# A pooled-mixer and state-space encoder block: u in one plain fp32 product by quarters, v from pooled x, squares from x rows, tables on VectorE

## The diff under test

u: the transposed x, scaled by the gain in place, is multiplied by the raw weights in plain fp32, in four quarters of 256 channels (two weight tiles each) and four blocks of 128 positions. The first quarter goes with the x tiles as they come; the others are computed block by block, with the small products of a state round in between, one round to each quarter. v: the rows of the 80 near positions are first multiplied by the pooling matrices (scaled by the token's factor), which gives pooled x for each of the four windows, and this is multiplied by w_in for 64 tokens; the pooling product on v falls away. The token's mean square comes from the rows of x, four more tiles of 1 MB (with the 80 near rows, 0.6 MB, besides), squared and summed by ScalarE. All tables and the C coefficients are built on VectorE, before round 0 and within each round; GpSimd keeps only one product at the end. The out tiles 8 to 15 (the pooling half) come ahead of the glu tiles, beside the last state round. H_hi, H_lo and the split weights are gone from SBUF; the places are laid out anew.

```diff
...
-    t = [("u", half, kq) for half in range(2) for kq in range(4)]
-    t += [("v", half, kq) for half in range(2) for kq in range(4)]
-    t += [("glu", 0, 0), ("pool", 0, 0), ("glu", 1, 0)] + [("glu", half, 1) for half in range(2)]
-    t += [("out", kt, 0) for kt in (*range(8, 16), *range(8))]
+    t = [("u", 0, 0)] + [("v", half, kq) for half in range(2) for kq in range(4)] + [("pool", 0, 0), ("u", 0, 1)]
+    t += [("rows", b, 0) for b in range(4)]
+    t += [("u", r, h) for r in (1, 2, 3) for h in range(2)]
+    t += [("out", kt, 0) for kt in range(8, 16)]
+    t += [("glu", half, kq) for kq in range(2) for half in range(2)]
+    t += [("out", kt, 0) for kt in range(8)]
...
+V_DONE = AT["v", 1, 3]
+U_RESIDENT = [n for n in range(TILES) if STREAM[n][0] == "u" and STREAM[n][1]]
+PE_ORDER = [n for n in range(TILES) if STREAM[n][0] != "rows"]
+USED_COUNT = {n: k + 1 for k, n in enumerate(n for n in PE_ORDER if n not in U_RESIDENT)}
+RAW_SLOT = [0, 1, 2, 3, 4, 5, 6, 7, 8, 9, 10, 0, 1, 2, 3, 4, 5, 6, 7, 8, 9, 0, 1, 2, 3, 10, 4, 5, 6, 7, 18, 8, 9, 11,
+            12, 13, 14, 0, 15, 16, 1, 2, 3, 10, 4, 5, 6, 17, 7, 18, 19]
+SLOTS = 20
+while len(RAW_SLOT) < TILES:
+    RAW_SLOT.append(RAW_SLOT[-SLOTS])
+FREED_BY = {11: "x", 12: "x", 13: "x", 14: "x", 15: "Z", 16: "Z", 17: "own", 18: "b u", 19: "C"}
+GFIN_AT = 60
...
+        place(0, 31, ("xp", 0))
+        place(V_DONE, 3, ("PLt", 0))
+        place(AT["pool", 0, 0], 3, ("jpool", 0))
+        place(AT["u", 0, 1], 11, ("lamTr", 0))
+        place(AT["u", 0, 1], 17, ("lamTi", 0))
+        n = AT["u", 1, 0]
+        place(n, 5, ("ut", 0))
+        place_bu(0, (n, 9), (n, 9), (n, 9), (n, 9))
+        place(n, 19, ("Z", 0))
+        for r in range(1, ROUNDS):
+            n = AT["u", r, 1]
+            first = r == 1
+            place(n, 1 if first else 13, ("C", r - 1))
+            place(n, 3 if first else 5, ("ut", r))
+            place(n, 11 if first else 19, ("lamTr", r))
+            place(n, 17 if first else 23, ("lamTi", r))
+            place_bu(r, *(((n, 21 if first else 27),) * 4))
+            place(*((AT["u", r + 1, 0], 6) if r < 3 else (AT["out", 8, 0], 3)), ("Z", r))
+        place(AT["glu", 1, 0], 3, ("C", 3))
+        place(AT["glu", 0, 1], 3, ("jglu", 0))
+        place(AT["glu", 1, 1], 3, ("jglu", 1))
...
-            eng.wait_ge(w_used, n + 1)
+            if STREAM[n][0] == "rows":
+                eng.wait_ge(rows_sq, STREAM[n][1] + 1)
+            elif n in U_RESIDENT:
+                eng.wait_ge(u_used, STREAM[n][1])
+            else:
+                eng.wait_ge(w_used, USED_COUNT[n])
...
-                if n == LATE_IN_XG:
-                    wait_tile(sp, V_DONE - 1)
-                elif RAW_BEFORE[n] is not None:
+                slot = RAW_SLOT[n]
+                if RAW_BEFORE[n] is not None:
                     wait_tile(sp, RAW_BEFORE[n])
-                elif RAW_SLOT[n] in RAW_AFTER:
-                    wait_tile(sp, RAW_AFTER[RAW_SLOT[n]])
-                    sp.wait_ge(xg_rdy, 1)
-                elif RAW_SLOT[n] in RAW_AFTER_SSM:
-                    wait_emptied(sp, LAST_C)
-                sp.dma_start(raw[RAW_SLOT[n]][:, :], weights[n]).then_inc(raw_full[RAW_SLOT[n]], 16)
+                elif FREED_BY.get(slot) == "x":
+                    wait_tile(sp, AT["u", 3, 1])
+                elif FREED_BY.get(slot) == "Z":
+                    wait_aux(sp, ("Z", ROUNDS - 1))
+                elif FREED_BY.get(slot) == "own":
+                    sp.wait_ge(s_rdy, 2 * ROUNDS)
+                elif FREED_BY.get(slot) == "b u":
+                    wait_aux(sp, ("bu", ROUNDS - 1))
+                elif FREED_BY.get(slot) == "C":
+                    wait_aux(sp, ("C", ROUNDS - 1))
+                src = x_rows[STREAM[n][1]] if STREAM[n][0] == "rows" else weights[weight_tiles(n)]
+                sp.dma_start(raw[slot][:, :], src).then_inc(raw_full[slot], 16)
             def load_x(q):
-                sp.dma_start(xs[:, 4 * q:4 * q + 4, :], xT[q]).then_inc(x_full[q], 16)
+                sp.dma_start(X[:, 4 * q:4 * q + 4, :], xT[q]).then_inc(x_full[q], 16)
             sp.dma_start(cs[:, :], small).then_inc(cs_full, 16)
+            load_x(0)
             load(0)
-            for k, full in ((0, x_first_full), (2, x_full[0])):
-                sp.dma_start(xs[:, k:k + 2, :], xT[0, :, k:k + 2]).then_inc(full, 16)
-            load(1)
             load_x(1)
+            sp.dma_start(near[:, :], x_near).then_inc(xn_full, 16)
+            for n in range(1, AT["u", 0, 1]):
+                load(n)
             load_x(2)
-            load(2)
+            load(AT["u", 0, 1])
             load_x(3)
+            sp.dma_start(c_in[:, :, :, :], c_raw_in).then_inc(c_full, 16)
+            sp.dma_start(res_row[:, :, :], x_own).then_inc(xo_full, 16)
+            for b in range(4):
+                load(AT["rows", b, 0])
+            sp.wait_ge(cf_rdy, 2)
             sp.dma_start(bb[:, :], blocks).then_inc(bb_full, 16)
-            load(3)
-            sp.wait_ge(h_lo, KT)
-            sp.wait_ge(squared, KT)
-            sp.dma_start(c_in[:, :, :, :], c_raw_in).then_inc(c_full, 16)
-            for n in range(4, TILES):
+            for n in range(AT["rows", 3, 0] + 1, TILES):
...
+                elif kind == "rows":
+                    n = AT["rows", r, 0]
+                    act.wait_ge(raw_full[RAW_SLOT[n]], 16 * RAW_USE[n])
+                    nc.scalar.activation(raw[RAW_SLOT[n]][:, :], raw[RAW_SLOT[n]][:, :], ACT.Square,
+                                         accum_out=vtok[:, r:r + 1]).then_inc(rows_sq, 1)
                 elif kind == "root":
...
-            lo(1)
-            add_squares(1, 4)
-            lo(2)
-            add_squares(4, 8)
-            add_squares(8, KT)
-            gp.wait_ge(factor_rdy, 1)
-            gp.wait_ge(c_full, 16)
-            output_products(nc.gpsimd, step, settle)
-            lo(4)
-            gp.wait_ge(powers_rdy, 1)
-            for r in range(1, ROUNDS):
-                wait_aux(gp, ("lamTi", r - 1))
-                lam_table(nc.gpsimd, step, settle, lam_tmp[1], r)
-                if r == 1:
-                    output_blocks(nc.gpsimd, gp, step, settle)
-                else:
-                    gp.wait_ge(s_rdy, 2 * (r - 1))
-                    phase_table(nc.gpsimd, step, settle, ph_tmp[1], RK * r, RK)
...
+            parameters_after_phase(near_root)
+            power_chain(nc.vector, step, settle)
+            small_dve("lam", 0)
+            small_dve("ph", 0)
+            dve.wait_ge(c_full, 16)
...
+            output_products(nc.vector, step, settle)
+            dve.wait_ge(xp_done, 8)
+            output_blocks(nc.vector, dve, step, settle)
+            small_dve("pmx", 0)
+            wait_tile(dve, V_DONE)
+            step(nc.vector.memset(rho_t[:, :, 0:1], 0.0))
+            for k in range(2):
+                ins = nc.vector.memset(U[0:OWN, k, U_INDEX[3], :], 0.0)
+            ins.then_inc(u_cleared, 1)
             token_mean()
-            last_of_table()
             token_rstd()
-            dve.wait_ge(squared, KT)
-            dve.wait_ge(h_lo, KT)
-            nc.vector.memset(U[0:OWN, U_INDEX[3], :], 0.0).then_inc(u_cleared, 1)
-            last_powers()
-            phase_table(nc.vector, step, settle, ph_tmp[0], 0, 2 * RK)
-            dve.wait_ge(ph_rdy, 1)
-            lo(5)
-            small_dve("xg", 0)
-            small_dve("skip", 0)
-            small_dve("rot", 0)
-            small_dve("front", 0)
-            lo(6)
-            dve.wait_ge(cf_rdy, 2)
-            small_dve("own", 0)
-            small_dve("rot", 1)
-            lo(7)
-            small_dve("front", 1)
-            for n in (7, 8):
-                for kind, r in dves.get(n, ()):
-                    small_dve(kind, r)
+            for r in range(ROUNDS):
+                small_dve("skip", r)
+                small_dve("rot", r)
+                small_dve("front", r)
+                small_dve("own", r)
+                if r < ROUNDS - 1:
+                    small_dve("lam", r + 1)
+                if r < ROUNDS - 1:
+                    small_dve("ph", r + 1)
+                small_dve("y", r)
+            small_dve("sgx", 0)
+            small_dve("sgx", 1)
+            small_dve("gated", 0)
+            small_dve("gated", 1)
+            small_dve("res", 0)
+            small_dve("res", 1)
+            small_dve("h2", 0)
+            small_dve("h2", 1)
+            small_dve("rms", 0)
+            small_dve("rstd2", 0)
+            for i in range(FB):
...
-                if kind == "u":
-                    hi, lo = w_hi[HI_SLOT[n]], w_lo[RAW_SLOT[n]]
-                    for s in range(4):
-                        kt = 4 * b + s
-                        if n == 0 and s < 3:
-                            pe.wait_ge(lo_part, s + 1)
-                        elif n == 0:
-                            wait_weights(pe, n)
-                        if a == 0:
```

(138 more changed lines are left out.)

582 lines of the change are left out of this document (228 added, 354 removed).

## The computation

```python
h = rms_norm(x, norm_mix)
u, v = split(h @ w_in)                       # 1024 channels each
lam_bar = exp(lam * exp(log_step)); b_bar = ((lam_bar - 1) / lam) * b
states = associative_scan(lam_bar, einsum(u, b_bar))       # over positions
g = gelu(Re(C states) + D u);  y_ssm = g * sigmoid(g @ w_glu + b_glu)
pooled = windowed_mean(v, (2, 4, 8, 16)) - v               # trailing windows, causal
y_pool = (pooled @ w_pool + b_pool) * pool_scale
x = x + concat([y_ssm, y_pool]) @ w_out
h = rms_norm(x, norm_ffn)
x = x + (silu(h @ w_gate) * (h @ w_up)) @ w_down
return rms_norm(x, norm_final)
```

## Baseline

| | us |
|---|---|
| three runs | 695.06, 702.51, 694.85 |
| median | 695.06 |
| the profiled execution's own time | 687.77 |
| its span on the slowest core | 686.2 |
| spans of all cores | 675.9 to 686.2 |
| busy: TensorE, VectorE, ScalarE, GpSimd | 480.6, 197.5, 77.5, 138.4 |
| share of the chain of waits in SyncE's queue | 54% |

### One profiled run, no edit

One profiled execution on the slowest core, in us unless ns is written; L12 is line 12 of the kernel. 1 busy time (PEld: TensorE's weight loads), 2 busy tenths in 40 slices (PEclk: granted clock), 3 DMA queues, 4 the chain that ended last, 5 costly groups with the idle time before them and its releaser, 6 DMA issues.

```text
span 686.2 us, 8082 instructions; the slowest of 8 cores (675.9 to 686.2 us)
## 1 busy us (share of the span) xinstructions
PE 480.6 (70%) x3080; PEld 284.4 (41%) x3080; DVE 197.5 (29%) x355; ACT 77.5 (11%) x124; POOL 138.4 (20%) x151
## 2 busy tenths in 40 slices
PE   1980869989998998667565666666665656666563
PEld 1870657867553634442333333242423233232321
DVE  4898987798388202000000000000000000000001
ACT  4560140211310201100000000000000000000002
POOL 0594739798850000000000000000000000000000
PEclk9995786999999999999999999999999999999998
DMA  8902010446996999999999999999999999999981
GB/s 250 329 26 82 11 62 1 184 123 182 273 332 191 288 327 335 351 350 343 317 347 343 346 342 326 344 344 347 343 340 339 333 347 342 340 336 341 344 298 42
DMA packets 26117, 185.97 MB, mean 271 GB/s; under 512 B 2912, under 2 KB 2912, under 8 KB 3936
## 3 DMA queue, kind: packets, MB, share of 16 engines
q1 hardware_dynamic: 26080, 185.46, 80.9%
HBM read 184.93 MB, written 0.52 MB: 270 GB/s over the span
## 4 chain that ended last, share of the span: by engine, by line
SPq 54%; DVE 13%; DMA 12%; PE 11%; issue 5%; POOL 4%; ACT 1%; DVEq 0%; POOLq 0%; ACTq 0%
SPq L432 53%; DMA raw<-weights 10%; PE ps L1356 2%; PE ps L1343 2%; PE ps L1266 2%; DMA xs<-xT 2%; POOL lam L663 1%; PE ps L1344 1%; PE ps L1345 1%; DVE lam_tmp_dve L652 1%; POOL lam L651 1%; DVE par L784 1%; DVE ZZ L780 1%; DVE par L780 1%; DVE par L789 1%
## 5 line engine op out<-in xcount | busy, mean ns | idle before, releaser
L1223 PE MATMUL ps<-raw,H 128*64 128x256 f32 x1408 | 171.4, 384 | 101.4 <-DMA raw<-weights 101.4
L1223 PEld LDWEIGHTS ps<-raw,H 128*64 128x64 f32 x1408 | 111.0, 136 | 164.7 <-issue 141.8
L1223 PE MATMUL ps<-raw,F 128*64 128x512 f32 x352 | 86.4, 609 | 46.4 <-DMA raw<-weights 46.4
L1147 DVE SCALAR_TENSOR_TENSOR fr<-ps,fin,sl 128x256 f32<-128x256 f32 x11 | 5.3, 483 | 377.1 <-PE ps L1223 377.1
L765 POOL TENSOR_TENSOR gres<-res_row,gfin 128x512 f32<-128x512 f32 x1 | 1.3, 1272 | 477.4 <-DVE res_row L1204 477.4
L1343 PE MATMUL ps<-w_hi,H_hi 128*128 128x512 f32 x128 | 56.2, 439 | 35.5 <-DVE w_lo L794 20.0
L1223 PEld LDWEIGHTS ps<-raw,F 128*64 128x64 f32 x352 | 25.3, 137 | 96.0 <-issue 96.0
L1344 PE MATMUL ps<-w_lo,H_hi 128*128 128x512 f32 x128 | 53.8, 420 | 0.0
L1345 PE MATMUL ps<-w_hi,H_lo 128*128 128x512 f32 x128 | 53.4, 417 | 0.0
L1343 PEld LDWEIGHTS ps<-w_hi,H_hi 128*128 128x128 f32 x128 | 26.1, 204 | 42.4 <-issue 36.5
L1356 PE MATMUL ps<-raw,xg 128*80 128x512 f32 x64 | 31.6, 623 | 0.0
(11 more groups left out here) (175 smaller groups left out, 443.5 us busy)
## 6 DMA issues: line engine op xcount, KB each, us to landing
raw<-weights SPq DMA_DIRECT2D x169, 1024.0 KB, 33.5
xs<-xT SPq DMA_DIRECT2D x3, 1024.0 KB, 18.4
bb<-blocks SPq DMA_DIRECT2D x1, 1536.0 KB, 27.5
xs<-xT SPq DMA_DIRECT2D x2, 512.0 KB, 10.8
c_in<-c_in SPq DMA_DIRECT2D x1, 512.0 KB, 4.0
x_rows<-x_own SPq DMA_DIRECT2D x1, 512.0 KB, 14.4
gfin<-norm_final SPq DMA_DIRECT2D x2, 256.0 KB, 15.3
out_rows<-res_row SPq DMA_DIRECT2D x2, 256.0 KB, 2.2
```

The lines of the kernel that those rows point to most:

```text
L1223: ins = mm(ps[OWN * h:OWN * h + OWN, bank, at_:at_ + n], stationary, moving[:, n * h:n * h + n], start=first, stop=last)
```

## Expected

The weight stream was taken to set the end once x is released: 236 + 437 + 15 = 688 us of span, plus 9 to the median, about 697; predicted 696 us, 8 in 10 between 666 and 720.

## Measured

Change in run time: +4.0%.

The changed kernel takes 719.86 us (median of four runs, 719.45 to 720.46) where the kernel before took 694.95 (four runs, 688.68 to 702.51); the ratio is 1.0405, with a 95% interval of 1.0323 to 1.0488. It is 4% slower. The forecast was 696 us. In some executions of a kernel the cores of one die show a lower granted clock than the others and end some per cent later; there the cores of the other die are compared.

The account below looks back on a forecast made before the run.

Parts of the forecast that it names:

- the weight stream sets the end: Whole kernel: the end depends only on how many weight tiles remain when places stop being short, at x's release.
- the release comes at 236 us: Last quarter of u: x is released near 236 us, from a first Z near 100 us and some 47 us a round.
- 142 tiles at 3.08 us and a tail of 15 us remain then, 452 us: Stream after x's release: 31 of 173 tiles are in; the other 142 take 437 us, plus a 15 us tail.
- a quarter of u takes 31 us of TensorE: u products on TensorE: plain fp32 takes 0.49 us for 256 columns, so 31 us a quarter.
- the 12 us of small products: State rounds on TensorE: the small products add about 12 us a round, making 43 us with a quarter of u.
- u in three fp32r terms had cost TensorE 163 us: u before the change: three fp32r terms of 0.43 us for 512 columns, 163 us for all of u.
- the chain through VectorE sets the round, with 47 us: State rounds: Z, sum in front, own states, next lam table, transposes and bu form a chain of some 47 us.
- the first Z comes near 100 us: Start of the state rounds: the first Z product near 100 us, with parameters and first tables fitting ahead of quarter 1.
- the short times of VectorE come back once GpSimd is idle: VectorE tables: 0.69 us for 512 elements, 0.18 rather than 0.68 us a parameter step, about 11.5 us a lam table.
- the four tiles of x rows cost 12 us by their bytes: Weight stream: the four added tiles of x rows cost 12 us of the 437 us for the remaining tiles.
- The median was put 9 us above the span: Measured time: the median run stood 9 us above the span before, so a span of 688 gives about 697 us.
- strongest way to the slower side: VectorE chain and transposes longer than counted: 57 us a round, release at 270 us, end at 731 us; slower by over 2% 0.22.

## Looking back

### Why the prediction was wrong

The main cause of the 4%: the changed kernel keeps x, and with it the places for weight tiles, until the last quarter of u is done, and puts three state rounds of 47 to 53 us each ahead of that point. Each round holds two chains of about one length, TensorE's products and the table and state work on VectorE. The weight stream, full until 113 us, stands nearly still until 252 us. Both kernels have 40 MB in at that point, but the changed one at 256 us and the one before at 240 us, and the changed one has then 463 us to go against 446, as five more weight tiles are still to come. 16 and 17 us are the 33 us between the spans of 686.2 and 718.9 us. With all work kept, only the small products of the last round put behind the last product of u and the places ordered to suit, the kernel took 704.2 us where it takes 718.9 unaltered (ratios 1.021 and 1.045 to the kernel before); at a like granted clock 12 us of this are the edit's own.

- That the weight stream sets the end, and that its state when x is released decides: right. Over the profiles the release moved between 223 and 256 us, and the spans between 683 and 719 us with it: 223.2 and 682.9, 241.7 and 704.5, 255.7 and 718.9. Two profiles lie off this line: the kernel with the last round put behind u, with 228.9 and 699.6, as its stream ran short of places again, and one with x on zeros, with 245.1 and 715.5 on its slowest core, which stays open.
- That the release comes at 236 us: 20 us too early. The first Z came 9 us late, the three rounds took 149.6 us in place of three times 47, and the rest is 2 us between them and the release.
- That 142 tiles at 3.08 us and a tail of 15 us remain then, 452 us: 11 us too short. The stretch took 463 us. 143 tiles landed in it, at 3.16 us each, and 11.6 us came behind the last (the kernel before: 138 tiles behind 240 us at 3.15 us, and the same 11.6 us). So 11 us lie in the time of a tile and 3 us in the one tile more, and the tail was put 3 us too long.
- That a quarter of u takes 31 us of TensorE: this step failed. The 192 products of quarters 1 to 3 took 116.2 us, 38.7 a quarter, 0.605 us each where 0.49 was half of a 512-column product of v, which multiplies 128x80 and not 128x128. The granted clock was mostly 0.81, between the two levels of 1.2 and 2.4 GHz, and in part 0.50, the lower one, where the old u in fp32r and v had run mostly at 1.00. On a core of the unaltered kernel that had 1.00 where this one had 0.81 the quarters took 34.1 us each, so 5 of the 8 us lie in that. With the 12 us of small products that the forecast had, TensorE's own work is 51 us a round, not 43. Between 140 and 240 us the slowest core's TensorE was busy for 98.7 of 100 us: the bound that the forecast put well under the VectorE chain was in truth level with it.
- That u in three fp32r terms had cost TensorE 163 us, so that plain fp32 would relieve it: wrong, and behind the whole change, though the sum for the release does not use it. The 163.4 us add up three lines whose records overlap. Counted once they are 103.2 us, where u now takes 150.6, 47 us more.
- That the chain through VectorE sets the round, with 47 us: right in size, wrong as the only bound. With every second product of the u quarters left out the rounds still took 45 to 49 us, and TensorE waited 39 us for VectorE; that run took 707.1 us. With the lam tables of three rounds left out instead, the slowest core's first two rounds stayed at 52 and 48 us at a granted clock of at most 0.81 (713.4 us), while cores that had 1.00 there took 48, 41 and 40 us and ended 12 us earlier than such cores do with the tables. With both left out the rounds fell to 37 to 43 us and the time to 684.5 us, 34 us less. Each round holds two chains of about one length.
- That the first Z comes near 100 us: it came at 109. x had landed by 57 us, but TensorE then waited 6.6 us for v's copy, which stands behind the scaling of x on ScalarE, and the rest of quarter 0 ran at a granted clock of 0.72 to 0.76 and ended near 87 us.
- That the short times of VectorE come back once GpSimd is idle: right. A parameter step fell from 679 to 192 ns. The Trainium skill, SBUF — State Buffer, "SBUF: two separate sides", states that GpSimd and VectorE share a pair of ports as an exclusive lock for a whole instruction; the trace agrees, with a drop of 487 ns per step against GpSimd steps of 1.3 to 1.4 us before.
- That the four tiles of x rows cost 12 us by their bytes: wrong as put. With their loads cut to 64 columns the kernel took 719.4 us, no less than unaltered. They are read while places are short, and reading less does not make a place.
- The median was put 9 us above the span, as before; it stood 1 us above. The 9 us lay between a median of 695.06 us and the span of an execution that itself took 687.8, and in the later runs the kernel before had medians of 687.9 and 687.8. That hid part of the miss: release 20 us late, the rest 11 us longer, minus 8, is the 23 us between the sum of 697 and 719.9.

The forecast named a longer round and a later release as its strongest way to the slower side (57 us a round, 731 us), and gave that side 0.22. The time went that way, with 50 us a round, but the forecast had put the longer round down to VectorE alone. That 719.9 us still lies inside its range of 666 to 720 is owed in part to the 8 us that were too much between span and median.

What stays open is what lowers the granted clock to 0.81. It stood in this kernel's u stretches on a part of the cores or on all of them in both profiles of the unaltered kernel, but which cores it takes changes between executions. With x scaled to zero it was absent in one profile and came in the other, with a mean of 0.80 to 0.81 over the span on the four cores of one die. The Trainium skill, TensorE: Matmul & The Clock Gate, Seeing it yourself, states a current limit of 13/16 that takes a whole die once three of its cores run dense matmuls, and that all-zero or all-ones operands don't trip. The level of 0.81 agrees; that zeros keep it away was not borne out, though here only one operand was zero. In a second profile of the unaltered kernel it was pairs of cores that differed (means of 0.94, 0.91, 0.90 and 0.92 over the span), where the page speaks of a die.

### What to carry to other kernels

In a kernel bound by its weight stream, ask of a change when the places for tiles come free, and what stands ahead of that point in TensorE's order; work that is only beside the last reader of a large buffer holds the whole stream. Where two engines pass a round back and forth, add up both the chain and each engine's own work: cutting one alone gave about 12 us at best, cutting both gave 34. Take a product's time from rows with the same shape and at the clock that it will get, and before adding up the busy times of several lines look whether their records overlap: here 163 us were in truth 103.

### What the runs showed of the hardware

Plain fp32 on 128x128 cost TensorE more than three fp32r terms here. At a granted clock of 1.00 one fp32r term of 512 columns started 0.227 us behind the other, so three terms are 0.34 us for 256 columns, where a plain fp32 product of 256 columns took 0.43 us (eight records, four products, in 1.73 us). At 0.81 the plain product took 0.525 us (eight records in 2.10 us). As it ran, all of u took 150.6 us in plain fp32 against 103.2 us.

Cores of one execution can run at different granted clocks in the same stretch, 0.87 and 0.81 as a mean over 140 to 260 us, and end 9 us apart, although the weight stream bounds the kernel: the clock enters through the moment at which places come free (last product of u at 247.5 and 256.6 us). The mean over that stretch does not fix the moment alone: with x on zeros two cores had 0.78 in it and their last product of u at 249.0 and 247.5 us. Between 300 and 700 us of that run, where TensorE waits for tiles, a clock of 0.81 filled more of the time than one of 0.99 (310 us busy against 256) and left the DMA rate as it was, 340 and 333 GB/s.
